# Differential attention: the combination between the two maxima, two of twelve combinations on ScalarE and GpSimd, and earlier query parts and division

## The diff under test

The combination of step j - 1 is put between the two maxima of step j on VectorE, where it stood behind both. For steps 8 and 10 it leaves VectorE: ScalarE multiplies E[1] by cc after the exponentials of the next step, and GpSimd adds E[0]. `query_lo` of heads 2 and 3 moves from steps 5 and 8 to steps 4 and 6. In layer 1 GpSimd makes the first division before the last query tile, and the store of v1 is issued after all divisions. One semaphore of the key copies is merged with another.

```diff
--- before.py
+++ after.py
@@ -319,7 +319,9 @@
 
         so_sq = cosq
         SO_C = 384
+        COMB_POOL = (8, 10)
         KEY_LO_AT = {2: (1, 1), 3: (2, 0), 4: (2, 1), 6: (3, 0), 7: (3, 1)}
+        QUERY_LO_AT = {4: 2, 6: 3}
         POOL_AT = [5, 7, 10, 12]
         SO_SUM_AT = [7, 10, 14]
         SO_AT = [3 * h + 6 for h in range(A_H - 1)]
@@ -398,7 +400,7 @@
             for n in range(5, SPLIT):
                 if n == UO0:
                     sp.wait_ge(S("k_hi"), 1)
-                    sp.dma_start(whi[HALVES[1], AT_SLOT[0]].bitcast(F32), whi[HALVES[0], AT_SLOT[0]].bitcast(F32)).then_inc(S("k_twice0"), 16)
+                    sp.dma_start(whi[HALVES[1], AT_SLOT[0]].bitcast(F32), whi[HALVES[0], AT_SLOT[0]].bitcast(F32)).then_inc(S("k_twice2"), 16)
                     keys_twice(1)
                     sp.wait_ge(S("at_tr"), 2)
                 if n == UO0 + 2:
@@ -572,6 +574,11 @@
                     beside(2 + g // 2)
             weight_lo(UO0)
             weight_lo(UO0 + 1)
+            for i in COMB_POOL:
+                nq, L = AT_TILES[i % 3][1], AT_KEYS[i % 3]
+                pool.wait_ge(S("at_comb"), i)
+                pool.wait_ge(S("at_scaled"), COMB_POOL.index(i) + 1)
+                nc.gpsimd.tensor_tensor(exps(i)[0:nq, 0, 0:L], exps(i)[0:nq, 1, 0:L], exps(i)[0:nq, 0, 0:L], ALU.add).then_inc(S("at_comb"), 1)
             pool.wait_ge(S("at_tr"), 1)
             pool.dma_start(H[:, :, :], io["xf"]).then_inc(S("h_in"), 16)
 
@@ -592,6 +599,14 @@
             pool.dma_start(v1[:, 3, 1, :], io["vc1"]).then_inc(S("kc1_in"), 16)
             for dst, src in ((cosf, io["cos"][:, F0:KV]), (sinf, io["sin"][:, F0:KV]), (cosq1, io["cosq1"]), (sinq1, io["sinq1"])):
                 pool.dma_start(dst[:, :], src).then_inc(S("tab1_in"), 16)
+            def divide(q):
+
+                pool.wait_ge(S("o_rd"), q + 1)
+                e = E2[:, q % E2_N]
+                tt(e, e, rd2[:, q % 2, :].unsqueeze(2).to_broadcast([P, 2, O_W]), ALU.mult).then_inc(S("o_norm"), 1)
+                if q == 0:
+                    pool.wait_ge(S("o_norm"), 1)
+
             query_masks()
             pool.wait_ge(S("k1_rope"), 2)
             pool.dma_start(out["k1"], K1[:, :]).then_inc(S("st"), 16)
@@ -602,12 +617,12 @@
                 for odd in range(2):
                     nc.gpsimd.tensor_copy(q2m[0:64, t // 4, :, odd, t % 4], by_frames(odd, t)).then_inc(S("q2_beside"), 1)
                     pool.wait_ge(S("q2_beside"), 2 * t + odd + 1)
+                if t == KT - 2:
+                    divide(0)
+            for q in range(1, O_N):
+                divide(q)
             pool.wait_ge(S("v1_ev"), 1)
             pool.dma_start(out["v1"], v1[:, 1:4:2, 0, :]).then_inc(S("st"), 16)
-            for q in range(O_N):
-                pool.wait_ge(S("o_rd"), q + 1)
-                e = E2[:, q % E2_N]
-                tt(e, e, rd2[:, q % 2, :].unsqueeze(2).to_broadcast([P, 2, O_W]), ALU.mult).then_inc(S("o_norm"), 1)
 
             pool.wait_ge(S("c_init"), 4 * FT)
             pool.dma_start(out["edge"], edge[:, :, :, :]).then_inc(S("st"), 16)
@@ -804,6 +819,11 @@
                     a, nq = AT_TILES[t]
                     act.wait_ge(S("at_pv"), i + 1)
                     nc.scalar.copy(oT[:, h, a:a + nq], PS[:, 6, 0:nq]).then_inc(S("at_o"), 1)
+                if j - 1 in COMB_POOL:
+                    i = j - 1
+                    nq, L = AT_TILES[i % 3][1], AT_KEYS[i % 3]
+                    act.wait_ge(S("at_r"), 2 * i + 2)
+                    identity(exps(i)[0:nq, 1, 0:L], exps(i)[0:nq, 1, 0:L], scale=cc[0:nq, i % 2:i % 2 + 1]).then_inc(S("at_scaled"), 1)
                 if j in (1, 5):
                     split_hi((j + 3) // 4 + 1)
                 if j % 3 == 2 and j // 3 + 2 < A_H:
@@ -1123,11 +1143,6 @@
                                         PS[0:nq, 2 * m:2 * m + 2, :].rearrange("p b n -> p (b n)")[:, 0:L],
                                         AX_X, ALU.max, negate=True).then_inc(S("at_m"), 1)
 
-            def maxima(j):
-
-                for m in range(2):
-                    maximum(j, m)
-
             def key_masks(m):
 
                 rows = slice(64 * (1 - m), 64 * (1 - m) + 64)
@@ -1205,13 +1220,18 @@
                     stt(cc[0:nq, i % 2:i % 2 + 1], r2[0:nq, i % 2, 1:2], neglam[0:nq, 0:1], es0[0:nq, i:i + 1], ALU.mult, ALU.mult) \
                         .then_inc(S("at_r"), 1)
                 if 1 <= j < NA:
-                    maxima(j)
+                    maximum(j, 0)
                 if 1 <= j <= NA:
                     i = j - 1
                     nq, L = AT_TILES[i % 3][1], AT_KEYS[i % 3]
                     dve.wait_ge(S("at_r"), 2 * i + 2)
+                if 1 <= j <= NA and i not in COMB_POOL:
+                    if i - 1 in COMB_POOL:
+                        dve.wait_ge(S("at_comb"), i)
                     stt(exps(i)[0:nq, 0, 0:L], exps(i)[0:nq, 1, 0:L], cc[0:nq, i % 2:i % 2 + 1], exps(i)[0:nq, 0, 0:L],
                         ALU.mult, ALU.add).then_inc(S("at_comb"), 1)
+                if 1 <= j < NA:
+                    maximum(j, 1)
                 if j in (1, 2):
                     pool_rows(j + 1)
                 if j == 1:
@@ -1219,8 +1239,8 @@
                     key_lo(1, 0)
                 if j in KEY_LO_AT:
                     key_lo(*KEY_LO_AT[j])
-                if j in (5, 8):
-                    query_lo((j + 1) // 3)
+                if j in QUERY_LO_AT:
+                    query_lo(QUERY_LO_AT[j])
                 if j - 1 in POOL_AT:
                     pool_lo(POOL_AT.index(j - 1))
                 for u, step in UO_AT.items():
@@ -1602,14 +1622,14 @@
                     pe.wait_ge(S("k_lo"), 2 * h + m + 1)
                     pe.wait_ge(S("q_lo2"), 2 * h + m + 1)
                     if h == 0:
-                        pe.wait_ge(S("k_twice0"), 16)
+                        pe.wait_ge(S("k_twice2"), 16)
                         pe.wait_ge(S("q_beside"), m + 1)
                         pe.wait_ge(S("k_mask0"), m + 1)
                     else:
                         pe.wait_ge(S("q_beside_p"), 2 * h - 1 + m)
                 if t == 0 and m == 0:
                     if h:
-                        pe.wait_ge(S(f"k_twice{2 - h % 2}"), 64 if h == 3 else 32)
+                        pe.wait_ge(S(f"k_twice{2 - h % 2}"), (32, 48, 64)[h - 1])
                     pe.wait_ge(S("k_mask"), 1 + h if h < 3 else 4)
                 qcols = slice(a, a + nq)
                 if j:
```

## What the kernel has to compute

```
# layer 0, mixer A, per head: two softmaxes, one difference, one product with the values
s = einsum("bqhmd,bkhmd->bhmqk", q, k) * A_DH ** -0.5     # m = 0, 1
p = softmax(where(mask, s, -inf))
a = p[:, :, 0] - lam * p[:, :, 1]
o = einsum("bhqk,bkhe->bqhe", a, v)
# layer 1, mixer C, per head: softmax with a sink, keys of a window
p = softmax(concatenate([s, sink]))[..., :-1]
o = einsum("...kgqj,...jkd->...qkgd", p, v)
```

## The kernel as it stood

| what | value |
|---|---|
| time, median of 3 runs | 715.3 us (714.92 to 715.48) |
| time of the profiled execution, its span | 715.77 us, 714.2 us |
| TensorE matmul busy | 670.8 us (94%) |
| VectorE busy | 462.2 us (65%) |
| ScalarE busy | 341.6 us (48%) |
| GpSimd busy | 127.0 us (18%) |
| TensorE busy from 188 to 196 us, granted clock | 1.21 us of 8.00, 0.75 |
| TensorE busy from 196 to 212 us, granted clock | 15.27 us of 16.00, 0.91 |
| TensorE busy from 540 to 565 us, granted clock | 18.49 us of 25.00, 0.80 |

### Its profile

How to read it: one execution, slowest core, us unless ns; L and a number is a source line. 1 busy time by engine, 2 the same in 40 slices (tenths; PEclk the granted TensorE clock), 3 DMA queues, 4 the chain that set the end, 5 groups by cost and what they waited for, 6 DMA issues and landing times.

```text
span 714.2 us, 14202 instructions; the slowest of 8 cores (708.1 to 714.2 us)
## 1 busy us (share of the span) xinstructions
PE 670.8 (94%) x4622; PEld 634.1 (89%) x4622; DVE 462.2 (65%) x925; ACT 341.6 (48%) x713; POOL 127.0 (18%) x164
## 2 busy tenths in 40 slices
PE   7999999888699999989999999999996999999996
PEld 7988879867489999989999999998895899999996
DVE  3981213999973768787887888779667334444444
ACT  4955226777564636435444454445726443222222
POOL 2267204738800010010000000000034200000000
PEclk9999999999899999999999999999997999999999
DMA  8942113037122554344543544443981098888801
GB/s 252 260 148 89 59 52 110 26 86 175 31 104 69 165 135 157 106 139 157 148 120 121 165 156 150 142 123 123 320 281 62 25 287 270 287 275 279 274 21 38
DMA packets 29112, 106.84 MB, mean 150 GB/s; under 512 B 3728, under 2 KB 3920, under 8 KB 28528
## 3 DMA queue, kind: packets, MB, share of 16 engines
q1 hardware_dynamic: 27200, 99.10, 44.9%
q0 software_dynamic: 1840, 6.83, 3.2%
HBM read 101.65 MB, written 2.49 MB: 146 GB/s over the span
## 4 chain that ended last, share of the span: by engine, by line
PE 61%; DVE 18%; issue 10%; ACT 5%; DMA 2%; POOL 1%; DVEq 1%; SPq 0%; ACTq 0%; POOLq 0%
PE PS L1487 25%; PE PS L1508 14%; PE PS L1577 7%; DVE wlo L1006 6%; PE PS L1809 6%; DVE conv L1009 4%; DMA xraw<-xt 2%; ACT whi L636 1%; PE PS L1751 1%; PE PS L1699 1%; DVE nm L1122 1%; DVE v1T L1006 1%; PE PS L1517 1%; DVE resid L1006 1%; PE PS L1915 1%
## 5 line engine op out<-in xcount | busy, mean ns | idle before, releaser
L1006 DVE TENSOR_TENSOR wlo<-wraw,whi 128x1024 fp32r<-128x1024 f32 x90 | 110.7, 1240 | 48.3 <-ACT whi L636 48.3
L1487 PE MATMUL PS<-xhi,whi 128*128 128x322 f32 x368 | 116.4, 316 | 0.0
L1487 PE MATMUL PS<-xhi,wlo 128*128 128x322 f32 x368 | 114.5, 311 | 0.0
L1487 PE MATMUL PS<-xlo,whi 128*128 128x322 f32 x368 | 114.3, 311 | 0.0
L636 ACT CAST whi<-wraw 128x1024 fp32r<-128x1024 f32 x92 | 94.3, 1045 | 29.1 <-PEq L1582 10.7
L1508 PE MATMUL PS<-x,wbig 128*128 128x140 f32 x704 | 87.5, 283 | 0.0
L1508 PEld LDWEIGHTS PS<-x,wbig 128*128 128x128 f32 x704 | 85.4, 190 | 0.0
L1487 PEld LDWEIGHTS PS<-xlo,whi 128*128 128x128 f32 x368 | 69.9, 190 | 0.4
L1487 PEld LDWEIGHTS PS<-xhi,wlo 128*128 128x128 f32 x368 | 69.7, 189 | 0.0
L1487 PEld LDWEIGHTS PS<-xhi,whi 128*128 128x128 f32 x368 | 69.3, 188 | 0.4
L1006 DVE TENSOR_TENSOR resid<-PS,resid 128x320 f32<-128x320 f32 (+3 forms) x112 | 48.4, 459 | 28.5 <-PE PS L1487 11.0
(11 more groups left out here) (258 smaller groups left out, 1439.1 us busy)
## 6 DMA issues: line engine op xcount, KB each, us to landing
wraw<-w SPq DMA_DIRECT2D x92, 512.0 KB, 3.8
wbig<-w SPq DMA_DIRECT2D x82, 512.0 KB, 5.7
xraw<-xt SPq DMA_DIRECT2D x3, 1024.0 KB, 15.0
whi<-whi SPq DMA_DIRECT2D x7, 256.0 KB, 3.7
resid<-xf POOLq DMA_DIRECT2D x1, 1288.0 KB, 9.1
xraw<-xt SPq DMA_DIRECT2D x2, 512.0 KB, 7.4
out_v<-values POOLq DMA_DIRECT2D x1, 768.0 KB, 8.0
invc<-invc POOLq DMA_DIRECT2D x1, 644.0 KB, 5.3
```

What stands on the lines that cost most here:

```text
L1006: return nc.vector.tensor_tensor(dst, a, b, op)
L1487: last = nc.tensor.matmul(dst, w, x, start=start and i == 0, stop=stop and i == 2, skip_group_check=check)
```

## A guess before measuring

The prediction took TensorE, working in program order and idling only where another engine is late, as the bound. It summed 715.3 - 2.9 + 6.7 - 2 = 717.1, said 717.0 us, range 711.5 to 721.0.

## On the chip

The kernel now needs 1.4% more time.

The changed kernel takes 726.45 us (median of 7 runs), the kernel before 715.67 us (median of 8): a ratio of 1.0139, 95% interval 1.0125 to 1.0153, so some 10 us slower. The forecast was 717.0 us with a range of 711.5 to 721.0.

A forecast was written before the change was run, and what follows sets the result against it.

The forecast's parts named there:

- The wait: Layer 0 attention, steps 8 and 10: transposes some 3.4 us later each behind ScalarE's product and GpSimd's sum, plus 6.7 us.
- the 1.7 to 1.9 us forecast: Layer 0 attention, combinations 8 and 10: GpSimd's sum, estimated from its 1.02 us for 512 columns.
- the price of a wait: Layer 0 attention, steps 8 and 10: transposes some 3.4 us later each, plus 6.7 us, without a clock term.
- the gain of 2.9 us from the query parts of the last head: Layer 0 attention: copies moved to the sixth step; of TensorE's 6.8 us idle about 3 remain, minus 2.9 us.
- 2 us off in layer 1: Layer 1: first division before the last query, ready near 540.6 instead of starting at 543.40; 2 us off, not 4.
- 4.9 us of gains: The two terms taken off: 2.9 us in layer 0's attention and 2 us for layer 1's earlier division.

## Afterwards

### Why the prediction was wrong

**The main cause: two combinations handed to ScalarE and GpSimd stand on TensorE's path, and TensorE pays twice for them, in the wait and in the clock after it.** With all twelve combinations on VectorE and everything else of the change kept, the kernel took 715.75 us against 716.62 us before (ratio 0.9988); with the two handed away it took 726.45 us (ratio 1.0139).

- *The wait was forecast, and as a sum its size was right.* The prediction put the transposes some 3.4 us later for each of the two steps, 6.7 us in all. With the clock held up by spare work on TensorE during both waits the kernel took 721.85 us (ratio 1.0078), 0.90% or 6.4 us more than with all combinations on VectorE, give or take 1.8 us. In the traces, by the medians of the eight cores, step 8 has 2.7 us of it and step 10 4.2 us, so that the sum came out so near is in part luck. The make-up is as forecast: for step 8 ScalarE's product starts only behind both exponentials of the next step (at 202.84 us, when the second exponential's sum was read at 202.62), takes 1.00 us, GpSimd's sum 1.93 us, and TensorE transposes 0.26 us after it. GpSimd's sums, 1.93 and 2.20 us, were somewhat longer than the 1.7 to 1.9 us forecast. VectorE would have needed one instruction of 1.08 us, and GpSimd's sum alone is 1.8 times that; the Trainium skill, "GPSIMD Engine Reference", section "Engine selection", advises VectorE for elementwise work with two inputs and calls GpSimd about 2 times slower, which these rows bear out. VectorE's own combination of step 9 waits for GpSimd's sum too, 1.55 us, but its next maximum then waits another 1.51 us for TensorE's scores, so that wait is not on the path.
- *The step that failed: the price of a wait was taken to be its length.* TensorE sat idle 3.35 and 4.56 us on the slowest core, and behind each wait the granted clock was low: 0.66 and 0.50 as means of the 5 us that followed, against 1.00 between the two. Sixteen products with the values took 3.62 us instead of 1.95. With spare matmuls in the two waits the clock stayed at 1.00 and the kernel took 721.85 us instead of 726.45 us: by the ratios, 4.4 us were the clock, give or take 1.8 us. The prediction's sum has no term for it, though its own trace shows it: before the change TensorE idled 6.79 us, and the next four score products took 0.73, 0.63, 0.63 and 0.63 us where the same four took 0.45, 0.39, 0.40 and 0.39 us in the head before. The Trainium skill, "TensorE: Matmul & The Clock Gate", section "What's actually happening", describes a gate between 1.2 and 2.4 GHz that goes by how busy the engine has lately been; the trace agrees, with 0.50 after the idle stretch and 1.00 when spare work filled it.
- *The second step that failed: the gain of 2.9 us from the query parts of the last head, moved to an earlier step.* The prediction read it from the slowest core, whose scores waited 6.79 us for a combination of 3.09 us and two subtractions of 3.04 us (it calls them copies); in the same run the other cores waited 2.78 to 6.81 us. Both were long because they stood beside GpSimd's work on weights, 188.83 to 194.38 us: on core 4, where that work began only at 190.63 us, behind them, the combination took 1.20 us, the subtractions 1.35 us, and the scores waited 2.78 us. After the change the wait of these scores is 0.77 us on six cores, with two more waits of 0.73 and 1.03 us behind it. On the two slowest cores the gap only moved: the scores wait 3.72 us, since on the slowest a key part took 3.35 us and a factor cc (one column, by which the second exponentials are multiplied) 1.92 us while GpSimd worked on weights. With all combinations on VectorE, the time from the factor cc of step 0 to that of step 8 fell only from 51.70 to 51.13 us by the median of the cores, and from there to the transposes of step 11 from 21.17 to 19.82 us, 1.9 us in all.
- *The third: 2 us off in layer 1.* The first transposes did come 3.2 us earlier after the first divisor (2.27 instead of 5.46 us). But the next scores came only 1.0 us earlier. They wait for VectorE's part of the last query tile, which came 0.9 us later (4.23 instead of 3.34 us after the first divisor), as VectorE's query part before it took 1.52 us beside the early division instead of 0.64. And ScalarE's copy of the transposes came no earlier (7.24 instead of 7.10 us), as the trace has it behind later exponentials. With the division put back in its old place the kernel took 725.64 us (ratio 1.0134), the same within the interval.

The forecast summed 6.7 us of waits less 4.9 us of gains, 1.8 us slower. By their ratios to the kernel before, the runs give 6.4 us of waits and 4.4 us of clock, less 0.9 us for the rest of the change (which its interval does not tell from zero), 9.9 us; the ratio 1.0139 is 9.9 us of 715.67. These terms are differences of ratios and add up by their making; the traces, read apart from them, have 9.95 us more between the factor of step 8 and the transposes of step 11.

Left open: how much of the 1.9 us gained in the attention belongs to the early query parts, how much to the new order of combination and second maximum, and how much to the merged semaphore; they were not run apart.

### What to carry to other kernels

Before work is handed from a loaded engine to two idle ones, lay the new chain end to end: when the first helper's queue reaches it, each piece, each hand-over, and where the waiting engine stands in its own order then; a busy share of 18% says nothing about that. If the waiting engine is TensorE, add the work behind the wait at the lower clock, read from a place in the same trace where it idled as long. And read a gap on several cores before taking its full length as a gain: one that a collision of two engines makes is different on each, and may only move.

### What the runs showed of the hardware that was not expected

A VectorE instruction with one column per partition can take 1.92 us. The factor cc, 0.22 us on most steps, began at 191.63 us while GpSimd's subtraction of a weight ran from 190.85 to 193.53 us, and ended at 193.55 us. The key part that took 3.35 us began 0.11 us after GpSimd's earlier subtraction and ended 1.09 us after it; alone it takes 1.21 us. In layer 1 two query subtractions of VectorE, 0.64 us before the change, took 1.52 us beside GpSimd's early division and ended 0.16 us after it. All three look like VectorE held until GpSimd's instruction was done, not slowed in proportion. The Trainium skill, "SBUF — State Buffer", section "Who interferes with whom", says that a VectorE instruction with two SBUF inputs and a GpSimd instruction that reads SBUF exclude each other for the whole instruction; all three pairs of rows agree with it.

Spare matmuls of a tile of ones, 38 matmul records in 4.48 us, were enough to keep the granted clock at 1.00 through the second wait, and the transposes behind them began no later: 3.38 us after the factor of step 11, against 3.37 us without them.
